# Strassen's seven products in five residual products and the four wide recurrent feature products, and a new load order in the scan

### Which function is being tuned?

```python
# first block, end of the mixer
x = x + gate * (merged @ w_out)                       # 512 x 1024 x 1024

# second block
# spatial mixer, layers 0 and 3 (only layer 0 updates the context)
x = x + gate * (s @ sgu_w_out)                        # 512 x 2048 x 1024
ctx = ctx + c_gate * (s_ctx @ sgu_w_out)              # 256 x 2048 x 1024, layer 0
# recurrent layer: features from shifted mixes of the tokens
h_mix[n] = h + mu[n] * (0.5 * (left + right) - h)
r, k, v, z = (h_mix[n] @ w_in[n] for n in range(4))   # 768 x 1024 x 1024 each, z through silu
# ... two low-rank features, a scan over chunks in both directions, and
x = x + gate * (y @ w_out); ctx = ctx + c_gate * (y_ctx @ w_out)   # 768 x 1024 x 1024
# latent attention
x = x + gate * ((o * silu(z)) @ mla_w_out)            # 512 x 2048 x 1024
```

### What was edited?

Where a product had eight tiles of output features, they are taken in pairs (p and p + 4). The two tiles of outputs, two halves of the inputs and two halves of the tokens form a 2 by 2 block product, computed as seven products of half size (Strassen's scheme). Five of the seven need a sum of two weight blocks, made by VectorE for every pair, and five need a sum of two token blocks, made by VectorE once for each stage (once for each feature). Every product goes to a PSUM bank of its own. VectorE adds each into one or two of the four quarters of the result: 12 additions a pair in a residual stage. In the features ScalarE writes the quarters first from products 2 and 5, and VectorE does 8 additions a pair. Weights are loaded as pairs, in tiles twice as large. The residual product of the feed-forward (w_down, 22 input tiles) stays as it is.

```diff
+class StrassenResidual(Stage):
+    ORDER = (2, 5, 4, 3, 1, 6, 7)
...
+    def tensor(self, pe):
+        for p in range(KD // 2):
+            self.w.landed(pe, p // 2, p % 2)
+            for i, n in enumerate(self.ORDER):
+                if n in self.A_SUMS:
+                    pe.wait_ge(self.a_ready, 5 * p + self.A_ORDER.index(n) + 1)
+                    w = self.a_sums[n]
+                else:
+                    w = self.a(p, *self.A_PLAIN[n])
+                if n in self.B_PLAIN:
+                    x = self.b(*self.B_PLAIN[n])
+                else:
+                    x = self.b_sums[n]
+                    if p == 0:
+                        pe.wait_ge(self.b_ready, self.B_ORDER.index(n) + 1)
+                if p > 0:
+                    pe.wait_ge(self.added, 7 * (p - 1) + i + 1)
+                products(self.nc, self.chip.bank(i, self.t), [(w[:, k], x[:, k]) for k in range(self.half)]).then_inc(self.summed, 1)
+            pe.drain().then_inc(self.w.used(p % 2), 1)
+    def vector(self, dve):
...
+        def add(p, i, n):
+            dve.drain()
+            dve.wait_ge(self.summed, 7 * p + i + 1)
+            for half, j, sign in self.RESULTS[n]:
+                m = p + KD // 2 * half
+                for x, gates, cols in self.pieces[j]:
+                    last = v.scalar_tensor_tensor(x[:, m], self.chip.bank(i)[:, cols], gates[sign][:, m:m + 1], x[:, m], ALU.mult, ALU.add)
+            last.then_inc(self.added, 1)
+        a_sum(0, 2)
+        a_sum(0, 5)
+        for n in self.B_ORDER:
+            b_sum(n)
+            if n in self.A_SUMS:
+                a_sum(0, n)
...
+        for p in range(KD // 2):
+            for i, n in enumerate(self.ORDER):
+                add(p, i, n)
+                if n in self.A_SUMS and p + 1 < KD // 2:
+                    a_sum(p + 1, n)
...
-        Residual(chip, "w_out1", KD, lambda k: merged[:, k], part(2, 0)),
+        StrassenResidual(chip, "w_out1", merged, [(x_lat, part(2, 0), TL)], A_WORK, A_HL),
...
 class RwkvFeatures(Stage):
     def vector(self, dve):
...
+        for n in range(3):
+            mix(n)
+        dve.drain()
+        for n in (2, 5):
+            a_sum(0, 0, n)
+        for n in S.B_ORDER:
+            b_sum(0, n)
+            if n in S.A_SUMS:
+                a_sum(0, 0, n)
+        for g, c, p in self.steps():
+            if p == 1 and c < 3:
+                mix(c + 3)
+            for i, n in enumerate(self.PRODUCTS):
...
     def tensor(self, pe):
...
+        for g, c, p in self.steps():
...
+                products(self.nc, self.bank(i), [(w[:, k], x[:, k]) for k in range(self.HALF)]).then_inc(self.summed, 1)
+            pe.drain().then_inc(self.w[c].used(p % 2), 1)
...
 class RwkvScan(Stage):
     def sync(self, sp):
...
         inverse(0)
+        for u in range(2):
+            sp.wait_ge(b4.bonus_stored[u], 16 * (KD // 2))
+        terms(0, 1)
         b4.store_blocks(sp, KD - 1)
         for u in range(2):
-            sp.wait_ge(b4.bonus_stored[u], 16 * (KD // 2))
             sp.wait_ge(b4.stored[u], b4.STORED * (KD // 2) + b4.STORED)
-        for m in range(KD):
+        blocks(1)
+        terms(0, 2)
+        for m in range(1, KD):
             if m + 1 < KD:
                 blocks(m + 1)
-            if m > 0:
-                terms(m, 0)
+            terms(m, 0)
+            inverse(m)
             terms(m, 1)
-            if m > 0:
-                inverse(m)
             terms(m, 2)
```

More of the change, by code:

```diff
@@ L137, in tiles, with tile_pairs @@
     return w.reshape(k // P, P, m // P, P).transpose(2, 1, 0, 3).reshape(m // P, P, -1)
+def tile_pairs(w):
+    t = tiles(w)
+    n, p, words = t.shape
+    return t.reshape(2, n // 2, p, words).transpose(1, 2, 0, 3).reshape(n // 2, p, 2 * words)
 def columns(v):
@@ L196, in prepare @@
                                    tiles(w_in[:, G0 + D:G0 + 2 * D]), tiles(g["w_o_att"][0])], 2)
-    a["w_out1"] = tiles(g["w_out"][0])
+    a["w_out1"] = tile_pairs(g["w_out"][0])
     up = tiles(g["w_up"][0])
@@ L225, in prepare2 @@
         a[f"sgu_bs{layer}"] = np.broadcast_to(g["sgu_b_s_2"][j].reshape(1, -1), (P, SGU_G * P))
-        a[f"w_sgu_out{layer}"] = tiles(g["sgu_w_out_2"][j])
+        a[f"w_sgu_out{layer}"] = tile_pairs(g["sgu_w_out_2"][j])
     for n, name in enumerate("rkvz"):
-        a["w_rwkv_" + name] = tiles(g["rwkv_w_in_2"][0, n])
+        a["w_rwkv_" + name] = tile_pairs(g["rwkv_w_in_2"][0, n])
     both = lambda w: tiles(np.concatenate([w[0], w[1]], 1))
@@ L232, in prepare2 @@
     a["w_lora2"] = np.stack(second, 2).reshape(1, P, -1)
-    a["w_rwkv_out"] = tiles(g["rwkv_w_out_2"][0])
+    a["w_rwkv_out"] = tile_pairs(g["rwkv_w_out_2"][0])
     w = g["mla_w_in_2"][0]
@@ L242, in prepare2 @@
     a["w_mla_head"] = np.concatenate([uq, ukv], 2)
-    a["w_mla_out"] = tiles(g["mla_w_out_2"][0])
+    a["w_mla_out"] = tile_pairs(g["mla_w_out_2"][0])
     return a
@@ L1480, in vector, with __init__, b, a @@
                 last.then_inc(self.added, 1)
+class StrassenResidual(Stage):
+    ORDER = (2, 5, 4, 3, 1, 6, 7)
+    A_SUMS = {2: ((1, 0), (1, 1), ALU.add), 5: ((0, 0), (0, 1), ALU.add), 1: ((0, 0), (1, 1), ALU.add),
+              6: ((1, 0), (0, 0), ALU.subtract), 7: ((0, 1), (1, 1), ALU.subtract)}
+    A_ORDER = (2, 5, 1, 6, 7)
+    A_PLAIN = {3: (0, 0), 4: (1, 1)}
+    B_SUMS = {4: ((1, 0), (0, 0), ALU.subtract), 3: ((0, 1), (1, 1), ALU.subtract), 1: ((0, 0), (1, 1), ALU.add),
+              6: ((0, 0), (0, 1), ALU.add), 7: ((1, 0), (1, 1), ALU.add)}
+    B_ORDER = (4, 3, 1, 6, 7)
+    B_PLAIN = {2: (0, 0), 5: (1, 1)}
+    RESULTS = {1: ((0, 0, 1), (1, 1, 1)), 2: ((1, 0, 1), (1, 1, -1)), 3: ((0, 1, 1), (1, 1, 1)), 4: ((0, 0, 1), (1, 0, 1)),
+               5: ((0, 0, -1), (0, 1, 1)), 6: ((1, 1, 1),), 7: ((0, 0, 1),)}
+    def __init__(self, chip, name, y, parts, b_at, a_at):
+        super().__init__(chip)
+        self.kt = y.shape[1]
+        self.half = self.kt // 2
+        self.w = Weights(chip, name, KD // 2, 2 * self.kt * P)
+        self.y, self.t = y, y.shape[2] // 2
+        self.b_sums = {n: chip.view(b_at + i * self.half * self.t, self.half, self.t) for i, n in enumerate(self.B_SUMS)}
+        self.a_sums = {n: chip.view(a_at + i * self.half * P, self.half, P) for i, n in enumerate(self.A_SUMS)}
+        assert b_at + 5 * self.half * self.t <= A_END and (a_at + 5 * self.half * P <= A_W or a_at >= A_WORK)
+        self.pieces = [[], []]
+        self.negated = []
+        at = 0
+        for i, (x, gate, n) in enumerate(parts):
+            minus = chip.view(A_SMALL + 8 * i, KD)
+            self.negated.append((minus, gate))
+            first = 0
+            while first < n:
+                j = (at + first) // self.t
+                width = min(n - first, self.t * (j + 1) - at - first)
+                self.pieces[j].append((x[:, :, first:first + width], {1: gate, -1: minus}, slice(at + first - self.t * j, at + first - self.t * j + width)))
+                first += width
+            at += n
+        self.a_ready, self.b_ready, self.summed, self.added = (
+            chip.sem(name + "_" + n) for n in "a_ready b_ready summed added".split())
+    def b(self, k, j):
+        return self.y[:, self.half * k:self.half * k + self.half, self.t * j:self.t * j + self.t]
+    def a(self, p, i, k):
+        return self.w.view(p % 2, 4, self.half * P)[:, 2 * i + k].rearrange("p (k m) -> p k m", m=P)
+    def sync(self, sp):
+        self.w.load(sp)
+    def tensor(self, pe):
[18 more added lines that the diff above has]
+    def vector(self, dve):
+        v = self.nc.vector
+        def a_sum(p, n):
+            first, second, op = self.A_SUMS[n]
+            self.w.landed(dve, p // 2, p % 2)
+            v.tensor_tensor(self.a_sums[n], self.a(p, *first), self.a(p, *second), op).then_inc(self.a_ready, 1)
+        def b_sum(n):
+            first, second, op = self.B_SUMS[n]
+            v.tensor_tensor(self.b_sums[n], self.b(*first), self.b(*second), op).then_inc(self.b_ready, 1)
+        def add(p, i, n):
[12 more added lines that the diff above has]
+                a_sum(0, n)
+        for minus, gate in self.negated:
+            v.tensor_scalar(minus, gate, -1.0, None, ALU.mult)
+        for p in range(KD // 2):
[3 more added lines that the diff above has]
+                    a_sum(p + 1, n)
@@ L1797, in sgu_layer @@
     gate = modulated(chip, layer, 2)
-    ctx = (lambda k: s[:, k, TL:T], gate[1]) if nt == 6 else (None, None)
+    parts = [(chip.view(A_XL, KD, TL), gate[0], TL), (chip.view(A_XC, KD, TC), gate[1], TC)]
     return [norm2(chip, layer, nt == 6), SguValues(chip, layer, nt), SguMix(chip, layer, j, nt, side),
-            Residual(chip, f"w_sgu_out{layer}", KG, lambda k: s[:, k, 0:TL], gate[0], *ctx)]
+            StrassenResidual(chip, f"w_sgu_out{layer}", s, parts[:2 if nt == 6 else 1], SGU_V + KG * T, A_HL)]
 class Project(Stage):
@@ L2172, in mla_layer @@
             Mla(chip), GateO(chip),
```

(150 more changed lines are left out.)

### What did one profiled run look like?

One profiled execution on the slowest core, in us unless ns is written; L12 is line 12 of the kernel. 1 busy time (PEld: TensorE's weight loads), 2 busy tenths in 40 slices (PEclk: granted clock), 3 DMA queues, 4 the chain that ended last, 5 costly groups with the idle time before them and its releaser, 6 DMA issues.

```text
span 5726.4 us, 69071 instructions
## 1 busy us (share of the span) xinstructions
PE 5057.3 (88%) x28334; PEld 2812.8 (49%) x28334; DVE 2112.3 (37%) x3535; ACT 1201.3 (21%) x2119; POOL 713.5 (12%) x910
## 2 busy tenths in 40 slices
PE   6977778899999989998799636999789999999999
PEld 3556635554344434555455325898434444343443
DVE  2447753431133121673220385455224454301110
ACT  2113312320011011210100352232113333201120
POOL 0014300000000000110000276552000000000000
PEclk9989988899999999999899857999989999899999
DMA  3311140012112211442022355443110000022122
GB/s 142 100 63 75 67 153 33 19 59 91 64 66 75 77 54 52 153 151 99 30 77 86 123 199 165 105 112 81 39 50 18 18 18 18 15 81 75 65 71 73
DMA packets 157522, 445.78 MB, mean 78 GB/s; under 512 B 73760, under 2 KB 74016, under 8 KB 139552
## 3 DMA queue, kind: packets, MB, share of 16 engines
q1 hardware_dynamic: 134368, 349.15, 17.9%
q0 software_dynamic: 22848, 92.29, 4.5%
HBM read 372.18 MB, written 69.21 MB: 77 GB/s over the span
## 4 chain that ended last, share of the span: by engine, by line
PE 64%; issue 10%; DVE 7%; POOLq 7%; PEld 5%; DMA 2%; ACT 2%; POOL 1%; DVEq 1%; PEldq 0%; SPq 0%; ACTq 0%
PE psum L373 46%; PE psum L2255 6%; PEld psum L373 5%; POOLq L2305 2%; POOLq L2303 2%; PE psum L1981 2%; PE psum L1980 2%; PE psum L635 1%; PE psum L2003 1%; DVE sbuf L1078 1%; PE psum L1261 1%; DVE sbuf L650 1%; DVE sbuf L1375 1%; PE psum L1229 1%; PEld psum L1724 1%
## 5 line engine op out<-in xcount | busy, mean ns | idle before, releaser
L373 PE MATMUL psum<-sbuf 128*128 128x512 f32 (+4 forms) x8640 | 3209.1, 531 | 197.2 <-DVEq L1472 52.6
L373 PEld LDWEIGHTS psum<-sbuf 128*128 128x128 f32 (+1 forms) x8640 | 1567.6, 191 | 1804.2 <-issue 1743.1
L2903 PE MATMUL psum<-sbuf 64*64 64x64 f32 (+1 forms) x10752 | 426.1, 238 | 17.1 <-SPq L2814 8.3
L2903 PEld LDWEIGHTS psum<-sbuf 64*64 64x64 f32 x10752 | 413.6, 138 | 32.2 <-issue 13.7
L2255 PE MATMUL psum<-sbuf 128*128 128x512 f32 (+1 forms) x1088 | 356.6, 489 | 31.3 <-DVE sbuf L2235 30.2
L2255 PEld LDWEIGHTS psum<-sbuf 128*128 128x128 f32 x1088 | 206.7, 190 | 181.2 <-issue 162.1
L1478 DVE SCALAR_TENSOR_TENSOR sbuf<-psum,sbuf 128x512 f32<-128x512 f32 x64 | 42.3, 682 | 654.5 <-PE psum L373 654.5
L1698 POOL TENSOR_TENSOR sbuf<-sbuf 128x768 f32<-128x768 f32 (+1 forms) x32 | 42.6, 1335 | 1535.2 <-DVEq L1760 1327.7
L585 DVE CUSTOM_DVE_ANT_0 sbuf<-sbuf 128x1024 f32<-128x1024 f32 x160 | 212.3, 1327 | 37.9 <-DMA sbuf<-w_side 22.1
L2500 PE MATMUL psum<-sbuf 64*128 64x512 f32 (+2 forms) x192 | 84.6, 697 | 145.7 <-ACT sbuf L2574 67.2
L3028 ACT ACTIVATE sbuf<-psum 128x256 f32<-128x256 f32 (+3 forms) x384 | 128.7, 368 | 368.5 <-PE psum L2903 288.7
(11 more groups left out here) (280 smaller groups left out, 4806.9 us busy)
## 6 DMA issues: line engine op xcount, KB each, us to landing
sbuf<-w_side POOLq DMA_DIRECT2D x128, 512.0 KB, 3.8
sbuf<-w_sgu_uz SPq DMA_DIRECT2D x32, 1088.0 KB, 5.6
sbuf<-terms SPq DMA_DIRECT2D x115, 256.0 KB, 2.8
sbuf<-w_up SPq DMA_DIRECT2D x22, 1024.0 KB, 4.8
sbuf<-w_merge SPq DMA_DIRECT2D x8, 2560.0 KB, 9.1
sbuf<-w_sgu_v SPq DMA_DIRECT2D x8, 2048.0 KB, 8.1
sbuf<-w_sgu_out SPq DMA_DIRECT2D x16, 1024.0 KB, 4.8
terms<-sbuf SPq DMA_DIRECT2D x8, 1920.0 KB, 11.5
```

What stands on the lines that cost most here:

```text
L373: last = nc.tensor.matmul(out, w, x, start=(n == 0), stop=(n == len(pairs) - 1))
L2903: last = t.matmul(out[hs], lhs[hs], rhs[hs], start=start, stop=stop)
```

### What were the times without the change?

| what | value |
|---|---|
| median of 3 runs | 5737.3 us (5733.22 to 5747.66) |
| the profiled execution's own time | 5728.36 us |
| its span in the trace | 5726.4 us |
| PE busy | 5057.3 us, 88% of the span |
| PEld busy (weight loads, beside PE) | 2812.8 us |
| DVE busy | 2112.3 us, 37% |
| ACT busy | 1201.3 us, 21% |
| POOL busy | 713.5 us, 12% |
| chain of work that ended last | PE 64%, issue 10%, DVE 7%, POOLq 7%, PEld 5% |
| mean granted TensorE clock | 0.934 of full speed |

### What happened to the run time?

Faster: a run takes 1.6% less time than it did.

The changed kernel takes 5642.19 us (median of 4 runs, 5636.49 to 5644.27); runs of the kernel before beside it have a median of 5735.26 us. The ratio is 0.9841 with a 95% interval of 0.9824 to 0.9858: 93 us, 1.6% faster. The profiled execution took 5644.27 us for a span of 5641.8 us.

A forecast was written before the change was run, and what follows sets the result against it. TensorE was taken to bound every changed stage: 109 us from fewer columns plus 22 from the scan's order, less 20 given back, makes 111, so 5737 - 111 = 5626 us, range 5598 to 5668.

The forecast's parts named there:

- the costs that it set aside: At six stage starts, 36 drains of TensorE at pair ends and the tails: 20 us given back.
- An eighth of the columns, 109 us: Changed residuals and wide features: seven half-size products for eight save 67 us of 536 and 42 of 336, together 109.
- The slower case of the forecast: Each of 252 products stalls about 0.9 us on VectorE or weight loads: 227 us back, 5833 us; chance of slower 0.04.
- VectorE's new work stays hidden: In residuals and features, VectorE's sums and additions stay behind matmuls; w_out1 is tightest, some 9.5 us against 12.6 a pair.
- The scan's new order, 22 us: In the scan, the load order removes the 8.3 us terms wait and most of 27.2 for the inverse: 22 us.

### Why the prediction came out as it did

The kernel got 93 us faster (5735 to 5642 us, ratio 0.9841) because TensorE streams an eighth fewer columns in six stretches that it bounds before and after: their matmuls went from 864.6 to 775.3 us. A kernel that kept everything new but did one product of the seven twice took 5741.7 us, as long as the kernel before (ratio 1.001). The forecast was 5626 us within 5598 to 5668, and its direction and its main mechanism held. It had 111 us saved where 93 were measured; some 12 of the 18 us between are its term for the scan, which failed, and 6 the costs that it set aside.

- **An eighth of the columns, 109 us.** The matmuls saved 89. The forecast had set aside 20 for starts, drains and tails, so its net was also 89; the traces give a net of 83. Where the difference between 109 and 83 lies:
  - 30 gaps of 0.26 to 0.52 us between pairs, 8.5 us: the drains, near the forecast of 0.3 each. In these stretches the kernel before drained TensorE only after each feature, and only there it shows such gaps (0.26 to 0.29 us).
  - Each product's own start, left out of the forecast. With 16 matmul instructions to a product of 384 columns the pace is 36.43/112 = 325.3 ns an instruction, with 8 it is 18.33/56 = 327.3. That is an estimated 33 ns a product, 8 us over 252 of them.
  - The starts, 7.7 us, of which the tails gave 1.7 back. The forecast had the first block sums ahead of TensorE at six starts, 1.2 us each. In the five residuals they were 0.7 to 1.5 us, and a kernel without the sums was rid of 0.9 to 1.4 us of that idle time. In the feature stage it was something else: there two low-rank products ahead of the first pair took 1.9 us longer, at a granted clock of about 0.80 in place of 0.86. Some 3 us are not assigned.
- **The weight loads stay hidden.** The slower case of the forecast (5833 us) had weight loads or VectorE stall every product. Weight loads take 192 ns each in the mean, and matmul instructions of 256 columns, each with a weight load of its own, still follow each other every 24.48/112 = 218.6 ns. The Trainium skill, page "TensorE: Matmul & The Clock Gate", section "Step-by-step: what each phase is for", says that TensorE pulls a weight load ahead of matmuls in flight where the two do not conflict or the load goes to the background weight buffer; the trace agrees at this width, as load and matmul one after the other would take some 400 ns.
- **VectorE's new work stays hidden.** VectorE is busy 390 us more, yet between pairs TensorE idles 0.26 to 0.52 us. In a kernel without the block sums the pairs of the last residual took 24.41 us in place of 24.48. The forecast took w_out1 to be the tightest stage, with 9.5 us of VectorE to 12.6 of matmuls. The traces show 7.7 and 9.2 to 12.4 in w_out1's second and third pair, and less slack where a feature pair holds a mix: 15.6 us of VectorE to 18.3.
- **The scan's new order, 22 us: this step failed.** The scan got 10 us shorter by the two traces, and a kernel with the old load order put back was 13 us slower, with intervals nearly as wide as the difference. The forecast took away the 8.3 us wait for terms and most of the 27.2 us for the inverse, and let the first wait for the inverse (10.1 us), which hangs on GpSimd, stay in part. It did not count what the new order delays: the waits for terms grew from 8.3 to 15.9 us and the first long wait for the inverse from 10.1 to 13.2, so that both kinds together fell by 4 us only, from 35.5 to 31.1. The rest of the scan's 10 us is matmul time, 465 us in place of 470 for the same matmuls, which no run ties to the order.
  - SyncE waited for each of the five parts of a terms load, 2.8 us in the median from issue to landing, before it issued the next, so a load held its queue for 13 us and more. With terms ahead of GpSimd's first block, GpSimd began 34.9 us into the scan in place of 19.7. With that block loaded first, the kernel took 5632.87 us, not told apart from 5642.19: the long wait for the inverse went, and the waits for terms grew by 8.6 us. With the five parts issued at once, no wait for terms was left, but one of 11.5 us for the inverse (5629.42 us). With both edits both long waits were gone and the scan took 510.9 us in place of 524.6, in an execution that was the fastest of its kernel; its median, 5627.95 us, is that of the parts issued at once alone.
  - The Trainium skill, page "DMA: Bandwidth & Descriptors", section "Anatomy of one DMA — SWDGE (gpsimd) path", gives a transfer that GpSimd issues a fixed cost of about 2.0 us that does not grow with size, most of it the confirmation that the last byte has landed; with that section's figure for the bytes, a part of 256 KB would take an estimated 2.6 us. These loads are issued by SyncE, and the trace is near it: 2.5 us at the least and 2.8 in the median. Five parts one after the other took 15.8 us in the first such load (3464.6 to 3480.3), issued together 9.1 (3451.2 to 3460.3).

What stays open: the scan's length moves by up to 8 us between executions of the same order (524.6 to 532.4), so what the new order gives is known to several us only. Open too is why the idle time that no wait explains grew in the scan, from 5.4 to 19.5 us, when the parts were issued at once.

### What carries over to other kernels?

Where one engine bounds a stretch, less work for that engine pays in large part (here 83 of the 108 us that an eighth of the matmul time is), even if another engine takes on four times as much as is saved, as long as that engine keeps up within each round. Count the starts (the first sums, each pair's drain, each product's switch) and take them off. A stage that is paced by a serial queue is different: here, moving one load ahead gave back what it took. So first see why the queue is slow (here, a wait for every part), and only then reorder it.

### What was not expected of the hardware?

In four of the five residuals TensorE's first matmuls ran at a lower granted clock after the idle time at the stage's start, and the first pair shows it. The windows after (us, busy us of PE, PEld, DVE, ACT and POOL with counts, PEclk as a share of 2.4 GHz, DMA share, GB/s), first and second pair of w_out1 and of the last residual:

```profile
1514.40:1529.70 15.30, 15.30 (x56) 12.59 (x56) 14.76 (x25) 0.00 (x0) 0.00 (x0) 0.80 0.00 1
1530.00:1542.40 12.40, 12.36 (x56) 10.48 (x56) 7.65 (x17) 0.00 (x0) 0.00 (x0) 1.00 0.24 86
...
5534.00:5560.40 26.40, 26.40 (x112) 22.44 (x112) 24.88 (x25) 0.00 (x0) 0.00 (x0) 0.92 0.04 18
5560.70:5585.20 24.50, 24.48 (x112) 21.05 (x112) 10.90 (x17) 0.00 (x0) 0.00 (x0) 1.00 0.23 87
```

After 6.15 and 5.65 us of idle, with the clock at 1.00 in the matmuls ahead of it, the first pair got 0.80 and 0.92 of the clock, a mix of its levels 1.2 and 2.4 GHz, and took 3.0 and 2.0 us longer than the next. The loss did not grow with the idle time: after 13.53 and 22.90 us it was 1.8 and 2.3 us (recurrent output, first spatial mixer). After 2.94 us of idle (latent attention) the clock stayed at 1.00 and the first pair took the same 24.48 us as those behind it. The kernel before had much the same loss: 112.74 us for the last residual against 110.32 for the latent attention's, which does the same work.
